# The four K blocks of each pass, taken from the last to the first, in a single-core fp32 decoder layer

**Profile.** The page is one execution under the profiler, slowest core; times in us unless marked ns, Lnnn a source line. Parts: engine busy times, 40 slices in busy tenths (PEclk is TensorE's granted clock), DMA queues, the critical chain, the costliest instruction groups (busy, mean ns, idle before and its releaser), DMA issues.

```text
span 1790.8 us, 33505 instructions
## 1 busy us (share of the span) xinstructions
PE 1780.1 (99%) x12497; PEld 1773.6 (99%) x12497; DVE 949.2 (53%) x1082; ACT 707.1 (39%) x863; POOL 40.9 (2%) x87
## 2 busy tenths in 40 slices
PE   9999999999999999999999999999999999999998
PEld 8999999999999999999999999999999999999998
DVE  6666657566744444445565544455445544455543
ACT  6345454545533333334443333333333333333443
POOL 2001000000000000000000000000000000000000
PEclk9999999999999999999999999999999999999999
DMA  8546767686655455545445444444444544554452
GB/s 236 153 118 201 189 204 208 197 226 195 184 172 153 146 159 155 149 155 161 152 143 164 157 155 155 154 152 153 157 154 145 162 155 154 153 159 156 141 163 95
DMA packets 293652, 292.86 MB, mean 164 GB/s; under 512 B 10742, under 2 KB 291222, under 8 KB 293608
## 3 DMA queue, kind: packets, MB, share of 16 engines
q1 hardware_dynamic: 282260, 282.12, 51.7%
q10 hardware_dynamic: 11044, 9.81, 1.6%
q0 software_dynamic: 304, 0.34, 0.1%
HBM read 280.05 MB, written 12.17 MB: 163 GB/s over the span
## 4 chain that ended last, share of the span: by engine, by line
PE 99%; DMA 0%; SPq 0%; ACT 0%; ACTq 0%; issue 0%
PE ps L1549 97%; PE ps L1887 0%; DMA raw<-in_w_in_dram 0%; PE ps L1571 0%; PE ps L1705 0%; PE ps L1704 0%; PE ps L1774 0%; PE ps L1776 0%; SPq L417 0%; PE ps L1767 0%; SPq L419 0%; PE ps L1768 0%; PE ps L1770 0%; PE ps L1822 0%; PE ps L1755 0%
## 5 line engine op out<-in xcount | busy, mean ns | idle before, releaser
L1006 DVE TENSOR_TENSOR w_split<-raw,w_split 128x1024 fp32r<-128x1024 f32 x511 | 619.0, 1223 | 552.9 <-ACT w_split L648 549.9
L1549 PE MATMUL ps<-x_high,w_split 128*128 128x320 f32 (+2 forms) x4864 | 807.7, 306 | 0.3 <-ACT w_split L680 0.2
L648 ACT ACTIVATE w_split<-raw 128x1024 fp32r<-128x1024 f32 x511 | 531.7, 1055 | 634.1 <-PE ps L1549 627.2
L1549 PEld LDWEIGHTS ps<-x_high,w_split 128*128 128x128 f32 x4864 | 726.3, 188 | 2.2 <-issue 0.7
L1549 PE MATMUL ps<-x_low,w_split 128*128 128x320 f32 (+2 forms) x2432 | 447.3, 306 | 0.0
L1549 PEld LDWEIGHTS ps<-x_low,w_split 128*128 128x128 f32 x2432 | 375.8, 188 | 0.0
L1549 PE MATMUL ps<-u_high,w_split 128*128 128x320 f32 x2048 | 332.3, 304 | 0.0
L1549 PEld LDWEIGHTS ps<-u_high,w_split 128*128 128x128 f32 x2048 | 302.1, 188 | 0.0
L1549 PE MATMUL ps<-u_low,w_split 128*128 128x320 f32 x1024 | 186.6, 304 | 0.0
L1549 PEld LDWEIGHTS ps<-u_low,w_split 128*128 128x128 f32 x1024 | 156.9, 188 | 0.0
L1549 PE MATMUL ps<-merged_high,w_split 128*128 128x320 f32 x512 | 83.1, 304 | 0.0
(11 more groups left out here) (306 smaller groups left out, 777.4 us busy)
## 6 DMA issues: line engine op xcount, KB each, us to landing
raw<-in_w_in_dram SPq DMA_DIRECT2D x175, 512.0 KB, 4.0
raw<-in_w_up_dram SPq DMA_DIRECT2D x128, 512.0 KB, 3.8
raw<-in_w_down_dram SPq DMA_DIRECT2D x128, 512.0 KB, 3.4
raw<-in_w_o_dram SPq DMA_DIRECT2D x32, 512.0 KB, 3.9
C_state<-in_state_mlstm_C_dram SPq DMA_DIRECT2D x16, 512.0 KB, 7.1
raw<-in_state_mlstm_C_dram SPq DMA_DIRECT2D x16, 512.0 KB, 4.3
out_dram<-C_state ACTq DMA_DIRECT2D x8, 1024.0 KB, 8.2
raw<-in_p_a_dram SPq DMA_DIRECT2D x16, 512.0 KB, 4.5
```

What stands on the lines that cost most here:

```text
L648: a.activation(wh[:, s % RING, :, w0:w0 + GC], raw[:, s % RING], ACT.Copy).then_inc(high_done, 1)
L1006: v.tensor_tensor(wl[:, s % RING, :, w0:w0 + GC], raw[:, s % RING], wh[:, s % RING, :, w0:w0 + GC].bitcast(F32), ALU.subtract).then_inc(lo ...
L1549: return pe.matmul(out, lhsT, rhs, start=start, stop=stop)
```

**Timings so far.**

| | before |
|---|---|
| median of 3 runs | 1792.71 us |
| profiled execution | 1792.59 us |
| its span, first to last instruction | 1790.8 us |
| PE busy (matmul) | 1780.1 us, 99%, 12497 instructions |
| PEld busy (weight load) | 1773.6 us, 99% |
| VectorE busy | 949.2 us, 53% |
| ScalarE busy | 707.1 us, 39% |
| DMA | 292.86 MB, mean 164 GB/s |
| granted TensorE clock, mean | 0.999 |

**Reference program.**

```python
z = xn @ w_in + b_in                       # D_MODEL = 2048 -> D_IN
h_a = jax.nn.sigmoid(zo) * h               # h: mLSTM heads from z
merged = jax.nn.sigmoid(zga) * (h_a @ p_a) + jax.nn.sigmoid(zgb) * (y_b @ p_b)
x = x + merged @ w_o
u = jax.nn.relu(rmsnorm(x, g_ffn) @ w_up)  # 2048 -> 8192
x = x + (u * u) @ w_down                   # 8192 -> 2048
```

**Change tried.**

`blocks` takes the four K blocks of each pass in the order 3, 2, 1, 0 in place of 0, 1, 2, 3. The flags that open and close an accumulation move with it: the first product of a group is now that of block 3, the last that of block 0. The first unit of the program has code of its own and keeps its order.

```diff
                     for i, (wt, mt) in enumerate(((wh, rh), (wh, rl), (wl, rh))):
-                        for k in ks:
+                        for k in reversed(ks):
                             c = c0 + P * b
                             ins = product(acc[:, b, :], wt[:, w, k, c:c + P], mt[:, kb + k, c0:c0 + n],
-                                          start=first and i == 0 and k == 0, stop=last and i == 2 and k == UK - 1)
+                                          start=first and i == 0 and k == UK - 1, stop=last and i == 2 and k == 0)
                 return ins
```

**Predicted.** The prediction took TensorE to bound the kernel, its time being matmul count times pace. With nothing removed and no step dearer, the terms summed to 0 us: 1792.7 us, range 1786 to 1802 us, chance 0.6 of no change.

**Effect.** Change in run time: +2.0%.

The kernel after the change takes 1829.26 us (median of 3 runs, 1829.22 to 1830.11) against 1792.71 us: 1.0205 times as long, with a 95% interval of 1.0191 to 1.0219. It is 36.5 us slower. The profiled execution's span is 1827.5 us.

What follows compares the result with a forecast made beforehand.

Steps and rivals of the forecast that it cites:

- TensorE bounds the kernel, and only its pace can change: Where the change acts, TensorE holds 99% of the chain; time is matmul count times pace, one per 141.6 ns.
- No product, load, byte or wait is added: In the reordered loop, products, weight loads, bytes and waits all stay as they were; counted as 0 us.
- No dear step in either direction: Inside passes and at their boundaries, stepping up or jumping back costs the same, 142.5 and 141.3 ns per start; 0 us.
- The rival: Loop pace hangs on weight-to-activation address distance: 1.2 ns more on about 11,900 matmuls, ending at 1807 us; slower given 0.22.
- left the sign open: The same address-distance mechanism could equally give time back, to 1778 us; faster given 0.18.

**Why the prediction was wrong.**

**The main cause.** The change made the kernel 36.5 us slower (1792.7 to 1829.3 us) because going down through the K blocks changes the pattern of addresses in every product of the loop. Modulo 256 bytes, the weights that are loaded for the next product lay 64 past the activations being streamed, and now lie 192 past them. TensorE then takes 145.0 ns per product of 320 columns in place of 141.7. It was shown from both sides. With rows lengthened by 128 bytes in both kinds of tile, so that one block is 192 and no longer 64 modulo 256, the descending order ran at 141.7 ns (1797.7 us in all), and the ascending one at 145.0 ns (1828.8 us). So the direction itself is not what costs.

**TensorE bounds the kernel, and only its pace can change: right.** After the change the matmul and instruction counts and VectorE's and ScalarE's busy times were the same; TensorE's busy time grew by 36.2 us, nearly the whole loss.

**No product, load, byte or wait is added: right, and not enough.** It was taken to make the sum zero. The pace also contains what the addresses do, and that term was set to zero without a row that measured it; it came to 3.3 ns per product of 320 columns.

**"No dear step in either direction": the step that failed.** The prediction saw that the old order jumps back three blocks at each pass boundary at no cost (four starts of a pass in 0.57 us, eight of two passes in 1.13 us), and read this as a sign that going back is free. But a block is 1088 bytes of a partition in the weights' tile and 1344 in the activations' tiles, both 64 modulo 256, and a jump back of three blocks (-192) is the same as a step forward of one modulo 256. So the old trace held one value of the distance from streamed activations to next weights, 64, in all 11,880 products of this loop. An even pace at one value could say nothing on another. The sign of the step was the wrong thing to look for, and the remainder modulo 256 could have been worked out from the shapes, though no row of the kernel before says that 256 is the modulus.

**The rival was the truth, and underpriced.** The prediction named the distance between weights being fetched and activations being streamed as the strongest way to a slower end, and gave it 1.2 ns per product, 1807 us, from the spread of one timeline. That spread was rounding of starts: at 141.67 ns, four starts take 0.567 us and eight 1.133 us, which print as 0.57 and 1.13. The runs show 3.3 ns for 320 columns (33.3 us over 10,368 products), 4.9 ns for 336 columns, and a gain of 0.6 ns for 322. The prediction had the mechanism as a rival, but no row for its size, and it left the sign open. Other placements cost more: with the old order and 64 unused bytes between weights and activations the kernel took 1846.3 us.

**The range was too narrow for its own rival.** It ended at 1802 us, below even the 1807 us given for a case that was held likely enough to name. A mechanism whose size no row bounds should have widened the range upwards.

**What stays open.** The runs tie the pace to addresses modulo 256; they do not show what in the memory or in TensorE does it. That the two operands' relative placement matters is shown: 128 unused bytes between the weights' tile and the activations' tiles, which leave every step within a tile as it was, took the old order from 141.7 to 146.7 ns. Which of the distances that an order changes is the one that counts is less sure. In the kernels with longer rows, 768 products had activations whose rows were not lengthened, and only there does the distance to the next weights part from that between the weights just used and the next activations. Descending, these products took 146.7 ns, where the second distance would have given 145.0; that speaks for the first, but it is one case, with distances that alternate from block to block. The first can be told as well as the step from one weight tile to the next (64 or 192) together with a product's own distance, which is the same pair of numbers in other words. Distances that are not multiples of 64 bytes were not tried, and why 322 columns behave otherwise (their operands start 56 bytes into a row and not 64) was not tested.

**What to carry to other kernels.**

Where TensorE runs without a gap, each fp32r product with its own weight load, work out for each operand pair the distance in bytes, modulo 256, from the activations being streamed to the weights loaded next and to the product's own weights, before reordering products, changing a row length or adding a tile in front of another: with no instruction changed, 64 bytes of padding cost 54 us here. An even pace over a whole trace may only mean that row lengths keep one distance throughout; it does not make the pace a constant. If an order has to change, the row lengths can change with it, as the descending order got its pace back by rows 128 bytes longer. The values that were good here are no rule for other shapes; a run of the new placement decides.

**What the runs showed of the hardware that was not expected.**

The pace of a stream of fp32r products, each with its own weight load, changed with the addresses of the operands alone, at a granted clock of 0.998 or 0.999 in every run: 141.7, 145.0 or 146.7 ns for 320 columns, and 148.7 to 154.2 ns for 336. In the descending order a shift of 256 bytes changed none of its three paces by more than 0.1 ns. The cost is not a pause at one place: in the slow kernels the time between starts swings in a rhythm of its own for each placement, while the mean over a unit of products on u stays within 0.1 ns. Descending, the period is three products (145.0, 141.8, 148.2 ns), and with 128 unused bytes between weights and activations two (143.2, 146.8 ns); ascending it is four with 128 unused bytes and eight with 64 (141.5 to 151.7 ns).

The Trainium skill's page "SBUF — State Buffer", section "Who interferes with whom", gives TensorE two independent read ports, one for the moving operand and one for weight loads, and says that it never waits on anyone. If that independence held in every respect, the placement of one operand against the other could not change the pace; padding alone took products of 320 columns from 141.7 to 146.7 ns, and the measurement decides. Whether it is the ports that do this, no run here shows.

The Trainium skill's page "TensorE: Matmul & The Clock Gate", section "Back-to-back issue gap", says that the spacing of matmuls in such a stream is set by the load and the matmul together. The rows fit that, with matmuls and weight loads each busy for 99% of the span, but no run here separates the two. What the runs add is that the placement of the operands counts as well, by 3.3 ns for the change.
